# Value products of two attention units back to back in every second step, in a fused decoder block

**Trace summary.** One profiled execution on the slowest core, in us unless ns is written; L12 is line 12 of the kernel. 1 busy time (PEld: TensorE's weight loads), 2 busy tenths in 40 slices (PEclk: granted clock), 3 DMA queues, 4 the chain that ended last, 5 costly groups with the idle time before them and its releaser, 6 DMA issues.

```text
span 1128.7 us, 17125 instructions; the slowest of 8 cores (1122.1 to 1128.7 us)
## 1 busy us (share of the span) xinstructions
PE 989.3 (88%) x5055; PEld 435.3 (39%) x5152; DVE 705.5 (63%) x1053; ACT 554.4 (49%) x755; POOL 36.5 (3%) x52
## 2 busy tenths in 40 slices
PE   0186888879988999889999999989889999999998
PEld 0133343333333333333434343344444444444443
DVE  0135645664566668887777777785654655666667
ACT  2153567567867877776776768343123111111110
POOL 1000010000000000010000100001000000000000
PEclk9997889899999999999999999989989999999999
DMA  9993545211000022544444444534503404400013
GB/s 177 166 185 96 126 63 75 39 38 38 2 1 1 1 76 77 105 67 71 75 75 76 80 74 72 187 112 60 90 1 65 81 4 75 75 1 0 1 75 150
DMA packets 35944, 80.00 MB, mean 71 GB/s; under 512 B 1680, under 2 KB 10000, under 8 KB 35856
## 3 DMA queue, kind: packets, MB, share of 16 engines
q0 software_dynamic: 27392, 48.24, 26.8%
q1 hardware_dynamic: 8464, 30.66, 7.9%
HBM read 118.73 MB, written 8.39 MB: 113 GB/s over the span
## 4 chain that ended last, share of the span: by engine, by line
PE 75%; DVE 8%; issue 7%; ACT 5%; DMA 4%; another core or an unknown queue 1%; DVEq 0%; ACTq 0%; POOL 0%; SPq 0%; POOLq 0%
PE ps L751 20%; PE ps L765 19%; PE ps L727 5%; PE ps L804 5%; PE ps L649 5%; PE ps L680 5%; PE ps L782 4%; PE ps L794 3%; PE ps L818 3%; DMA arena<-w_ada 3%; ACT arena L937 2%; ACT arena L945 2%; PE ps L785 1%; DVE arena L1135 1%; DMA arena<-x 1%
## 5 line engine op out<-in xcount | busy, mean ns | idle before, releaser
L1135 DVE TENSOR_TENSOR arena<-arena 128x1024 bf16<-128x1024 f32 (+3 forms) x160 | 170.1, 1063 | 114.9 <-ACT arena L937 114.2
L765 PE MATMUL ps<-arena 128*128 128x512 bf16 x1001 | 226.0, 380 | 1.6 <-issue 0.5
L751 PE MATMUL ps<-arena 128*128 128x512 bf16 x1001 | 225.8, 379 | 1.5 <-issue 0.5
L937 ACT ACTIVATE arena<-ps 128x1024 f32<-128x1024 f32 (+3 forms) x160 | 142.9, 893 | 145.1 <-PE ps L804 134.6
L914 ACT ACTIVATE arena<-ps 128x512 f32<-128x512 f32 x96 | 57.3, 597 | 248.3 <-PE ps L751 246.5
L1106 DVE TENSOR_TENSOR arena<-arena 128x512 bf16<-128x512 f32 x128 | 88.7, 693 | 102.0 <-ACT arena L914 98.7
L945 ACT ACTIVATE arena<-arena 128x1024 bf16<-128x1024 f32 (+3 forms) x160 | 147.3, 921 | 0.1
L928 ACT ACTIVATE arena<-ps 128x1024 f32<-128x1024 f32 (+3 forms) x160 | 142.1, 888 | 7.7 <-PE ps L785 7.2
L751 PEld LDWEIGHTS ps<-arena 128*128 128x128 bf16 x1024 | 98.1, 98 | 119.9 <-issue 5.5
L765 PEld LDWEIGHTS ps<-arena 128*128 128x128 bf16 x1024 | 98.5, 98 | 118.6 <-issue 5.3
L1115 DVE TENSOR_TENSOR arena<-ps,arena 128x512 f32<-128x512 f32 x128 | 88.5, 691 | 32.3 <-PE ps L765 31.5
(11 more groups left out here) (93 smaller groups left out, 695.3 us busy)
## 6 DMA issues: line engine op xcount, KB each, us to landing
arena<-w_ff POOLq DMA_DIRECT2D x28, 1024.0 KB, 14.0
arena<-x SPq DMA_DIRECT2D x16, 512.0 KB, 5.7
arena<-w_ada POOLq DMA_DIRECT2D x16, 512.0 KB, 6.7
out<-arena SPq DMA_DIRECT2D x16, 512.0 KB, 2.7
arena<-w_in POOLq DMA_DIRECT2D x2, 3072.0 KB, 67.1
arena<-x SPq DMA_DIRECT2D x3, 2048.0 KB, 9.8
arena<-w_ada POOLq DMA_DIRECT2D x2, 2048.0 KB, 30.3
arena<-w_out SPq DMA_DIRECT2D x8, 512.0 KB, 3.7
```

The source lines that it names most:

```text
L751: last = pe.matmul(bank(BANK[g]), lhsT=ring[base + h][:, kc % 4, ffc * 128:(ffc + 1) * 128], rhs=h2T[t][:, kc, :], start=kc == 0, stop=kc ...
L765: last = pe.matmul(bank(BANK[g]), lhsT=gT[s % 2][:, ffc, tbi * 128:(tbi + 1) * 128], rhs=ring[base + 2 + h][:, ffc % 4, fh * 512:(fh + 1) ...
L937: act.activation(out=r_v[:, :, qlo:512], in_=BP[:, :, qlo:512], func=AF.Exp, scale=-1.0).then_inc(a_r, 1)
L1135: dve.tensor_tensor(out=a_v[n % 2][:, :, qlo:512], in0=u_v[n % 3][:, :, qlo:512], in1=r_v[:, :, qlo:512], op=ALU.mult).then_inc(v_a, 1)
```

**Timings so far.**

| what | value |
|---|---|
| time, median of 3 runs | 1127.0 us |
| profiled execution, its own time | 1130.22 us |
| span of its slowest core | 1128.7 us |
| TensorE busy over the span | 989.3 us (88%) |
| VectorE busy | 705.5 us (63%) |
| ScalarE busy | 554.4 us (49%) |
| chain that ended last | PE 75%, DVE 8%, issue 7%, ACT 5% |
| TensorE busy, 600 to 650 us | 48.42 of 50 us |
| VectorE and ScalarE busy, 600 to 650 us | 36.92 and 35.64 us |

**Reference program.**

```python
z = einsum("bthd,bshd->bhts", q, k) * scale        # 8 heads of 64, 2048 tokens
log_beta = log_sigmoid(z)
log_1mb = where(causal, log_beta - z, 0.0)
rc = cumsum(log_1mb, axis=3, reverse=True)
log_rem = concatenate([rc[..., 1:], zeros_like(rc[..., :1])], axis=-1)
a = where(causal, exp(log_beta + log_rem), 0.0)
o = einsum("bhts,bshd->bthd", a, v)                # stick-breaking attention
...
x = x + gate1 * (concat([rms_norm(y_conv), rms_norm(y_attn)]) @ w_out)
x = x + gate2 * (square(relu(h2 @ w_ff1)) @ w_ff2)
```

**Patch.** In every second step TensorE now issues the value products of two units, the even one and the odd one behind it; in the steps between it issues none. The even unit's product thus comes one step later than before, the odd unit's in the same step as before. On VectorE the weights of an odd unit stay ahead of the step's evictions, those of an even unit go behind them. No instruction is added or taken away, and buffers and waits have the same form.

```diff
@@ TensorE
-            n = step - FIRST - 4
-            if 0 <= n < NU:
+
+            odd = step - FIRST - 4
+            for n in ((odd - 1, odd) if 0 < odd < NU and odd % 2 == 1 else ()):
                 i, c, kb = UNITS[n]
                 qlo = qlo_of(n)
                 first = kb == 4 * i + 3
@@ VectorE
+        def weights(n):
+            qlo = qlo_of(n)
+            dve.wait_ge(a_r, n + 1)
+            if n >= 2:
+                dve.wait_ge(p_o, n - 1)
+            dve.tensor_tensor(out=a_v[n % 2][:, :, qlo:512], in0=u_v[n % 3][:, :, qlo:512], in1=r_v[:, :, qlo:512], op=ALU.mult).then_inc(v_a, 1)
+
@@
         for step in range(NSTEP + 1):
+
             n = step - FIRST - 3
-            if 0 <= n < NU:
-                qlo = qlo_of(n)
-                dve.wait_ge(a_r, n + 1)
-                if n >= 2:
-                    dve.wait_ge(p_o, n - 1)
-                dve.tensor_tensor(out=a_v[n % 2][:, :, qlo:512], in0=u_v[n % 3][:, :, qlo:512], in1=r_v[:, :, qlo:512], op=ALU.mult).then_inc(v_a, 1)
+            if 0 <= n < NU and n % 2 == 1:
+                weights(n)
             for task in (SCHED[step - 1] if step else []):
                 part(task)
+            if 0 <= n < NU and n % 2 == 0:
+                weights(n)
```

**Effect.** New time over old: 1.0965, so slower.

The changed kernel took 1236.9 us (median of 8 runs, 1235.8 to 1239.7), against 1129.3 us (median of 8) for the kernel before in the same comparison. The comparisons count only executions without a disturbance of the chip: over those the changed kernel takes 1.0965 times as long (95% interval 1.0949 to 1.0981), and in the last two experiments each kernel had just one such execution, so that those have single times and no interval.

What follows compares the result with a forecast made beforehand. TensorE was taken to set the pace in attention. Stalls of 32 us, less 10 us of saved switches and a few for banks freed earlier, gave about 20 us net loss: 1146 us, range 1120 to 1170.

Steps and rivals of the forecast that it cites:

- The chain: In attention: first product's end, even weights on VectorE, exp into r_v, log on ScalarE, then TensorE's running sum; 707.87 to 711.2 us.
- the mean stall: TensorE's wait behind late even weights, estimated at 0.4 us as the mean over 80 pairs, 32 us.
- the single step: The attention step followed in rows: twelve fill matmuls just no stall, eight most of 0.87 us, none over 1.5 us.
- a step without fill: Attention step on TensorE with no fill matmuls to cover the chain: a stall of over 1.5 us.
- the saved switch: On TensorE, one switch into and out of the narrow value product saved per pair: about 0.12 us, 80 times, about 10 us.
- The way to be wrong that was named: Most even steps carry twelve or more matmuls, the chain stays hidden, only saved switches count: about 1118 us; faster had chance 0.22.

Runs made afterwards that it cites:

- the last two experiments: The whole change with two bf16 r_v buffers, 1123.3 us; the whole change with three weight buffers and one bf16 r_v buffer, 1198.7 us; the kernel before took 1126.5 us.
- VectorE's half alone: Changed kernel with products back to one per step: even weights behind the evictions, two weight buffers; 1204.9 us, 1.0685 times the kernel before.

**Why the prediction was right in its direction and wrong in its size.**

**The main cause.** The change makes the even units' weights on VectorE late, and the next exp on ScalarE, which writes the only r_v buffer, has to wait for them. Behind that exp stand the log and the next exp in ScalarE's program, and TensorE waits for all three in its next step. In all, that exp waited 206.3 us for the weights, where before it mostly waited for TensorE. With two buffers for r_v (as bf16, which alone changed nothing) and everything else of the change in place, the kernel took 1123.3 us against 1126.5 us before, a single time each: the whole loss hangs on this one wait.

**The chain was right, its start was named too narrowly.** The prediction said that the weights can't start before the first of the two value products has ended, and that evictions (VectorE's and ScalarE's emptying of the banks that the matmuls of fill wrote) push them back further; to that it gave no size. The runs turn this round. With only the weights moved behind the evictions, products as before, the kernel took 1204.9 us against 1128.5 us: 76 of the 109 us. The late product added about 32 us: with the pair moved to the start of its step, VectorE's wait for it fell from 51.1 to 19.1 us and the kernel took 1205.6 us. With a third buffer for the weights, so that they need not wait for the late product at all, it still took 1198.7 us.

**The term that was mis-sized is the mean stall.** The prediction took 0.4 us as the mean over 80 pairs, 32 us. The measured loss is 109 us / 80 = 1.4 us: where 32 us of waiting were forecast, TensorE waited 54 us more for ScalarE and 12 us more elsewhere, and its matmuls ran 43 us longer at a lower clock. For the single step its chain was near: with eight matmuls of fill it expected a stall of most of 0.87 us, and in one such pair of steps of the changed kernel the exp into r_v began at 714.86 us, the log ran to 716.83, the next exp into u_v to 717.74, and the scores began at 717.89, with TensorE waiting three times in between, 0.91 us in all. The Trainium skill states, on its page "PSUM — Partial Sum Buffer" (Engine vs sequencer instructions), that the queues of ScalarE and VectorE are strictly first in, first out; the trace agrees, as the log and the exp that follow never passed the waiting exp.

The mean failed in three places. First, it weighted the bad steps too low: TensorE's waits for ScalarE ahead of the complement, the running sum and the scores grew by 54 us to 67.7, which is 0.68 us a pair more, and 21 of the 111 waits that they now are, those of over 1 us, make half of it, 34.5 us. For a step without fill it had written over 1.5 us; its own rows give 2.6 us (twelve times 0.22 us), and the longest wait measured was 2.6 us. Second, it followed the chain only to the running sum's matmul. The scores overwrite the bank that the exp into u_v reads, and that exp stands behind the log on ScalarE; the scores' waits for it are a small part, 6.2 us. Third, and most, it put the clock at nothing: 43 us.

**The clock made the loss larger.** The kernel with three weight buffers alone, which is as fast as the one before, and the changed kernel have the same 5152 matmuls in their records. TensorE was busy for 995.1 us in the one and 1038.2 us in the other, with spans of 1126.6 and 1235.6 us. So 43 of the 109 us are matmuls that ran longer, and 66 are added idle time, of which 54 are waits of the complement, the running sum and the scores for ScalarE (67.7 us, before 13.7). With every stretch of busy time multiplied by its granted clock the two come to 969.1 and 964.8 us: the 43 us are clock, not work. The mean granted clock in the attention fell from 0.97 to 0.91, and TensorE ran at 1.2 GHz behind stretches full of waits: four matmuls of one projection took 1.89 us in such a place and 1.02 us at 2.4 GHz a little later. The Trainium skill says on its page "TensorE: Matmul & The Clock Gate" (What's actually happening) that "the default state is throttled, and activity releases the throttle"; the trace agrees, the granted clock being 0.62 right after 4 us in which TensorE was busy for 2.12 us.

**The saving came and was taken back.** The prediction gave the saved switch 0.12 us in each of 80 pairs, 10 us. With pairs but without late weights the kernel took 1131.9 us, against 1128.2 us for the same buffers without pairs, so 4 us were lost. Yet where nothing waited a pair of full width took 1.60 us from running sum to scores over its two steps, against 1.72 us, and TensorE's work at full clock fell by 9 us. The term was of the right size; what it left out is that the same kernel stood idle for 5 us more, about what its waits for ScalarE grew by, and lost 4 us more to the clock.

**The way to be wrong that was named,** a chain hidden by twelve or more matmuls in most even steps, did not occur. Of the 153 steps that can be told apart in the trace of the changed kernel 45 hold twelve or more matmuls of fill with 512 columns, and 71 hold eight or nine. Nor did twelve always hide the chain: TensorE waited for ScalarE in 55 steps, before in 15, and 14 of the 55 came behind twelve or more.

What stays open: with two r_v buffers and the pairs the kernel ran 3 us under the kernel before, by a single time each. Over the eight cores of these two executions the mean span was 1118.4 us against 1122.0 us, so a small gain is likely; but no kernel had two r_v buffers without pairs, so it is not shown whether the pairs or the buffer gained it.

**What to carry to other kernels.**

Before an instruction is moved later, follow who frees which buffer with it: an engine with slack on the average can hold the one buffer that an engine in a tight loop has to write next, and everything behind that write in the second engine's program is late too. Then add up the chain to the last result that the pacing engine needs, not to the first. A second buffer at the link that passes the delay on (here 2 KB per partition, with bf16) was worth more here than an earlier start at the head of the chain: it brought back all of the 109 us, moving the pair to the start of its step 31 us.

**What the runs showed of the hardware that was not expected.**

Waiting costs TensorE twice: in the changed kernel 66 us of idle time came with 43 us of slower matmuls, and with VectorE's half alone 45 us (76 us of span less 31 us of busy time, 1026.3 against 995.1 us) with 31 us. Two narrow products in a row, four heads' matmuls of 512 columns, took 0.55 us from their start to the scores' start, where two separate ones took 0.34 us each. The step without a product gave nothing of this back (0.52 us from the running sum to the scores, where it had been 0.53 us to the product), and still the whole kernel gained nothing: a TensorE that is done earlier waited longer for ScalarE.
